# A hybrid DeltaNet and attention trunk on 8 cores: a window of 72 tokens in place of 128 behind the key and value projections

## The chip, the cores and the metric

The kernel runs on all 8 cores of one Trainium2 chip, as one program with one launch. A core works alone: nothing is exchanged between cores. The metric is the device time of the slowest core in microseconds (us). TensorE's clock has a full level of 2.4 GHz and a lower one of 1.2 GHz; the profile gives the granted clock as a share of full speed, so 1.00 is 2.4 GHz and 0.50 is 1.2 GHz, and a stretch or a core has a mean of what was granted in it.

## What is computed

512 latent tokens and 256 context tokens of 1024 features go through two layers. All is fp32. Cut to what matters here:

```python
# layer 0: bidirectional gated DeltaNet (4 heads of 128) beside attention (8 query heads, 2 key/value heads, 64 wide)
p = h @ w_in                      # keys, values, gates for all tokens; queries, output gate for latent tokens
y = concat([dn_output(o_lat, gate), attention(q, k_all, v_all)]) @ w_out
x = x + mod[2] * rms_norm(y)
h = modulate(rms_norm(x), mod[3], mod[4])
a, v = split(h @ ffn_w_up)        # conv_ffn: 1024 -> 2 x 2816
x = x + mod[5] * rms_norm((silu(dwconv(a, conv_w)) * v) @ ffn_w_down)
# layer 1: short gated convolution mixer, then the same kind of MLP
gate_b, gate_c, xt = split(h @ sc_w_in)
y = (gate_b * dwconv(gate_c * xt, conv_w)) @ sc_w_out
x = x + mod[2] * rms_norm(y)
x = x + mod[5] * rms_norm(conv_ffn(modulate(rms_norm(x), ...)))
```

The three convolutions over tokens are centred and 3 wide, so each reaches one token to either side. DeltaNet scans all tokens in both directions.

## The kernel before

Every core holds 64 tokens of the result (OWN). Keys, values and gates are computed on each core for all 768 tokens; queries and everything behind them only for a window of W = 128 latent tokens that holds the 64 and their neighbours. The arrays behind the projections are feature-major: 128 partitions of features, and the tokens of the window as columns.

The stages in order, with the profile's microseconds:

- 0 to 196: modulation vectors, norms, and the key and value projections (mm3, lines 500 to 508: weights and activations split into a high and a low part, three products, 256 or 512 tokens as columns).
- 197 to 241: queries, output gate and attention queries for the window (line 689). A weight tile of 128x128 is the stationary operand, the window's 128 tokens (hw) the moving one. Between the units stand `first_rows` (L622) and `key_products` (L649), which belong to DeltaNet's chunks of 128 and have 128 columns.
- 241 to 397: DeltaNet: inverses by blocks and the scan. Many of its products have 128x128 weights and 64 columns (turned_product L708, halves L719 and L726). `mod_columns` (L533) turns a modulation vector: 8 products of 128x128 weights by a single column each.
- 398 to 447: attention for the window: scores (L918, L919), turned probabilities (L893), values (L904 to L906).
- 447 to 842: the dense part: output projection, MLP, mixer, output projection, MLP. It reads some 100 MB of weights through a ring of 9 buffers of 1 MB (`unit`, SyncE), and all products are a 128x128 weight tile by the window: `two_tiles` (L943) with h_win or mix, and the down projection (L1009) with mid. Behind each output projection and each MLP stands `boundary`: a sum of squares over features by a product with ones (L957), root on ScalarE, reciprocal and products on VectorE, another sum of squares (L966), again root and reciprocal, then the next h_win.

TensorE's program is written by hand in this order; the other engines follow by semaphores. An fp32 product shows in the profile as two records of MATMUL, each with a record of LDWEIGHTS of its own (PEld); "x1792" for L943 with h_win is thus 896 products. All counts of records below are of such halves. Products with F32R operands (the split ones, and L904 to L906) have one record each.

Of the kernel before, what the change touches and what calls it, by code (L numbers as in the profile page):

```python
# [21 lines left out]
W = 128  # L22
EPS = 1e-6
# [53 lines left out]
def hybrid_trunk(nc, A, out):  # L77
    ctx = ExitStack()
    with ctx:
# [17 lines left out]
        xw = view(place("x_window", KC * W), "p (c t) -> p c t", t=W)  # L97
# [38 lines left out]
        hw = view(region("h_window", KC * W, 14), "p (c t) -> p c t", t=W)  # L136
# [5 lines left out]
        onorm = place("head_rstd", HEADS * W, F32, x_at + 12 * K)  # L142
# [17 lines left out]
        qT = view(region("qT", HEADS * W, 12), "p (h t) -> p h t", t=W)  # L160
        vT = view(region("vT", HEADS * ALL, 20), "p (h t) -> p h t", t=ALL)
        gT = view(region("gT", HEADS * W, 32), "p (h t) -> p h t", t=W)
        aq = view(region("aq", HEADS * W, 40), "p (h t) -> p h t", t=W)
        ak, av, ab = region("ak", ALL, 48), region("av", ALL, 51), region("ab", ALL, 54)
        cosT, sinT = region("cosT", SEQ, 58), region("sinT", SEQ, 60)
        oT = view(place("oT", HEADS * W, F32, slot_at[1]), "p (h t) -> p h t", t=W)
# [16 lines left out]
        tb = [heads(region(f"dn_tb{d}", HEADS * P, 108 + 2 * d)) for d in range(2)]  # L183
# [12 lines left out]
        PTh = [view(region(f"PTh{i}", NT * A_GROUP * W, a0, F32R), "p (n t) -> p n t", t=A_GROUP * W) for i, a0 in enumerate((88, 57))]  # L196
        PTl = [view(region(f"PTl{i}", NT * A_GROUP * W, a0, F32R), "p (n t) -> p n t", t=A_GROUP * W) for i, a0 in enumerate((100, 69))]
# [8 lines left out]
        mix = view(place("mix", KC * W, F32, x_at), "p (c t) -> p c t", t=W)  # L206
        yw = view(place("y_scaled", KC * W, F32, x_at + 4 * K), "p (c t) -> p c t", t=W)
        sq = view(place("squares", KC * W, F32, x_at + 8 * K), "p (c t) -> p c t", t=W)
        h_win = view(region("h_win", KC * W, 88), "p (c t) -> p c t", t=W)
        rs1, rs2 = region("rstd_post", W, 92), region("rstd_pre", W, 92.5)  # L210
        mid = view(region("mid", FC * W, 93), "p (c t) -> p c t", t=W)
        cv = view(region("sc_conv", KC * W, 104), "p (c t) -> p c t", t=W)
        gate = [view(region(f"gate{i}", 2 * W, 108 + i), "p (r t) -> p r t", t=W) for i in range(4)]
# [69 lines left out]
        def hyb_bank(u, stream, r):  # L283
            return bank(4 + u % 2, CTX, r * CTX) if stream == "ctx" else bank(lat_bank(2 * u + r), SEQ if u < U_SPLIT else W)

        def conv_jobs(u):

            if u < 4 or U_Q <= u < U_G:
                kind, first = (kT, 0) if u < 2 else (vT, 4) if u < 4 else (qT, 8)
                for stream in ("ctx", "lat") if u < 4 else ("lat",):  # L290
                    for r in range(2):
                        hd = 2 * ((u - U_Q if u >= U_Q else u) % 2) + r
                        cols = slice(0, W) if u > 4 else slice(0, CTX) if stream == "ctx" else slice(CTX, ALL)
                        yield stream, r, kind[:, hd, cols], hyb_bank(u, stream, r), first + hd
# [10 lines left out]

        NORM_GROUPS = [range(0, N_Q), range(N_Q, N_AK + 1)]
        STAT_BANK = (6, 7)
        NORM_COL, n_cols = [], 16 + 2 * MODS
        for e, t in enumerate(NORMS):
            NORM_COL.append(n_cols)  # L310
            n_cols += t.shape[1] // P * (1 if e < N_AQ else 2)
# [7 lines left out]
        LATE_NORMS = [(e, slice(c, c + 256)) for e in NORM_GROUPS[1] for c in range(0, NORMS[e].shape[1], 256)]  # L319
# [7 lines left out]
        def rope_table(t, e):  # L327
            return t[:, :].unsqueeze(1) if e else bh(t[:, 0:W], HEADS)

        def rope_tmp(e):  # L330
            return tmp[e][:, :].unsqueeze(1) if e else tmp[e][:, :].rearrange("p (h t) -> p h t", t=W)
# [35 lines left out]
        def gbank(g, j):  # L367

            return bank(2 * (j // 2) + g % 2, W, j % 2 * W)

        def gbank2(g, j):

            return bank(2 * j + g % 2, 2 * W)
# [5 lines left out]
        def ytile(t):  # L379

            return bank(4 + t % 2, W)
# [4 lines left out]
        def _(sp):  # L386
# [105 lines left out]
            for n in range(4):  # L492
                sp.wait_ge(sem("x_new"), 4 * 3 + n + 1)
                sp.dma_start(out[:, 2 * n * W:(2 * n + 2) * W], xw[:, 2 * n:2 * n + 2, :].rearrange("p c t -> p (c t)")).then_inc(sem("stored"), 16)
# [3 lines left out]
        def _(pe):  # L498
            mm, tr = nc.tensor.matmul, nc.tensor.transpose

# [76 lines left out]
            def norm_sums(e):  # L577
# [3 lines left out]
                for j in range(NORMS[e].shape[1] // P):  # L581
                    w = 1 if e < N_AQ else 2
                    i = mm(bank(STAT_BANK[g], w, NORM_COL[e] + w * j), norm_buf(e)[:, j * P:(j + 1) * P],  # L583
# [17 lines left out]
            def late_norm_rows(i):  # L601
# [4 lines left out]
                for j in range(2):  # L606
                    t = cols.start // P + j
                    dst = bank(7, P, 256 + j * P)
                    if e == N_Q:
                        c = NORM_COL[e] + t  # L610
                        n = mm(dst, nsm[:, c:c + 1].to_broadcast([P, P]), ident, start=True, stop=True)
                    else:
                        for half in range(2):
                            c = NORM_COL[e] + 2 * t + half
                            n = mm(dst[HD * half:HD * (half + 1)], nsm[:, c:c + 1].to_broadcast([P, HD]), ident, start=True, stop=True)
# [62 lines left out]
            for u in range(U_SPLIT, U_WOUT):  # L678
                pe.wait_ge(sem(f"q_in{u}"), 16)
                for r in range(2):  # L680
# [7 lines left out]
                    for k in range(KC):  # L688
                        i = mm(bank(lat_bank(t), W), qv[Q_SLOT[u - U_SPLIT]][:, k, r * P:(r + 1) * P], hw[:, k, :], start=k == 0, stop=k == KC - 1)  # L689
# [78 lines left out]
            def scores(k):  # L768
# [7 lines left out]
                for h in range(HEADS):  # L776
                    i = mm(bank(6, P, h * P), kT[:, h, chunk(k)], qT[:, h, :], start=True, stop=True)
# [11 lines left out]
            def outputs(k):  # L789
# [93 lines left out]
            for h in range(HEADS):  # L883
                pe.wait_ge(sem("osq"), h + 1)
                i = mm(bank(6, W, h * W), ones, tmp[h][:, 0:W], start=True, stop=True)
# [3 lines left out]
            def turn(i):  # L889
                pe.wait_ge(sem("Pn"), 2 * i + 2)  # L890
                pe.wait_ge(sem("PT"), i)
                for n in range(NT):
                    j = tr(bank(4 + n // 4, P, P * (n % 4)), prob[i % 3][:, n * P:(n + 1) * P], ident)  # L893
                j.then_inc(sem("Ptr"), 1)

            def values(g, part):
# [5 lines left out]
                b = bank(6)  # L902
# [9 lines left out]
            for i in range(A_HEADS + A_GROUP + 1):  # L912
                if i < A_HEADS:
# [4 lines left out]
                    mm(bank(b), aq[r, t, :], ak[r, 0:512], start=True, stop=True)  # L918
                    mm(bank(b + 1, CTX), aq[r, t, :], ak[r, 512:768], start=True, stop=True).then_inc(sem("sc"), 1)  # L919
# [34 lines left out]
            def square_sum(j, t):  # L954

                pe.wait_ge(sem("ysq"), KC * j + t + 1)
                return mm(bank(6, W), ones, sq[:, t, :], start=t == 0, stop=t == KC - 1)  # L957

            def boundary(j):
# [3 lines left out]
                for t in range(KC):  # L963
                    if t % 2 == 0:
                        pe.wait_ge(sem("xsq"), 4 * j + t // 2 + 1)
                    i = mm(bank(6, W, W), ones, sq[:, t, :], start=t == 0, stop=t == KC - 1)  # L966
# [69 lines left out]
        def _(act):  # L1036
# [47 lines left out]
            def deviations(g):  # L1084
                act.wait_ge(sem("nst"), NORM_GROUPS[g][-1] + 1)

                q_end = NORM_COL[N_AQ]
                for c, scale in ([(group_cols(0), 1.0)] if g == 0 else [(slice(NORM_COL[N_Q], q_end), 1.0), (slice(q_end, NORM_COL[-1]), 1.0 / HD)]):
                    i = nc.scalar.activation(nsm[:, c], bank(STAT_BANK[g])[:, c], ACT.Sqrt, scale=scale, bias=eps[:, :])
# [53 lines left out]
            def decay(k, dst, rows, again):  # L1143

                d, n = k % 2, CHUNK_ORDER[k % 2][k // 2]
                for h in range(HEADS):
                    c = 4 * d + h
                    i = nc.scalar.activation(dst[:, h, :], rows[:, h * P:(h + 1) * P], ACT.Abs, scale=-1.0,
# [84 lines left out]
            for h in range(HEADS):  # L1233
                nc.scalar.activation(tmp[h][:, 0:W], oT[:, h, :], ACT.Square).then_inc(sem("osq"), 1)
            act.wait_ge(sem("Vatr"), 2)
            nc.scalar.activation(onorm[:, :], bank(6), ACT.Sqrt, scale=1.0 / DK, bias=eps[:, :]).then_inc(sem("osd"), 1)
# [4 lines left out]
            def turn_hi(i):  # L1241
                g, t = divmod(i, A_GROUP)
                act.wait_ge(sem("Ptr"), i + 1)
                nc.scalar.activation(PTh[g][:, :, t * W:(t + 1) * W], bank(4, ALL).rearrange("p (n t) -> p n t", t=P), ACT.Copy).then_inc(sem("PTh"), 1)
# [864 lines left out]
```

## Time and profile before

| | |
|---|---|
| median of 3 runs | 827.73 us (827.57 to 864.45) |
| profiled execution, span of the slowest core (core 2) | 842.0 us |
| spans of the 8 cores in it | 825.4 to 842.0 us |
| TensorE busy, MATMUL / LDWEIGHTS | 756.5 us (90%) / 687.8 us (82%) |
| VectorE, ScalarE, GpSimd busy | 371.4, 266.1, 165.4 us |
| read from HBM | 157.30 MB, 187 GB/s over the span |

The profiled execution has no separate time beside its span: the 842.0 us run from the first to the last instruction of core 2, 14.3 us above the median of the runs. Busy shares are means over the whole span. In a row of the lines view a group has a line, an engine, an operation, out<-in, rows x columns of the weights, partitions x elements of the moving operand and its count, then busy time, mean duration of one, and the idle time before it. Records of one engine overlap, so the pace of a stream is busy time over count, not the mean duration.

### The profile page before, as it was taken

The numbers are of one execution on the slowest core, as the hardware profiler recorded it, in microseconds if no ns is written. First come the engines' busy times: TensorE is split into PE (matmuls) and PEld (weight loads), VectorE is DVE, ScalarE is ACT, GpSimd is POOL, SyncE is SP. The second block draws the span as 40 slices with busy tenths as digits, with TensorE's granted clock in tenths as the row PEclk, the third lists the DMA queues.
The fourth block names the chain that finished last, engine by engine and source line by source line (L and its number), as shares of the span: only waits on it lengthen the run. The fifth ranks groups of instructions, "written<-read, shape, count | busy, mean of one in ns | idle before, by whom it ended". The sixth has DMA issues, their size and how long they took to land.

```text
span 842.0 us, 12721 instructions; the slowest of 8 cores (825.4 to 842.0 us)
## 1 busy us (share of the span) xinstructions
PE 756.5 (90%) x5342; PEld 687.8 (82%) x5342; DVE 371.4 (44%) x776; ACT 266.1 (32%) x522; POOL 165.4 (20%) x101
## 2 busy tenths in 40 slices
PE   3889799999789888998889799999979997999996
PEld 0147689898788877897559699999969997999996
DVE  0466461457984895653571334442235203122101
ACT  2233776767552221225541411100121013111111
POOL 2000345353441247756130000000000000000000
PEclk9889976999875898999678788897888878889999
DMA  8933565286430001122548499889987994887760
GB/s 253 323 124 73 177 200 171 80 249 222 130 101 1 26 27 33 50 86 61 174 139 289 164 308 318 287 263 311 332 287 233 336 343 144 255 271 236 220 215 26
DMA packets 30440, 158.64 MB, mean 188 GB/s; under 512 B 3760, under 2 KB 4528, under 8 KB 19504
## 3 DMA queue, kind: packets, MB, share of 16 engines
q1 hardware_dynamic: 30384, 157.84, 58.5%
q8 instruction: 42, 0.69, 0.3%
q14 instruction: 14, 0.11, 0.0%
HBM read 157.30 MB, written 0.52 MB: 187 GB/s over the span
## 4 chain that ended last, share of the span: by engine, by line
PE 67%; DVE 13%; DMA 7%; ACT 5%; issue 4%; POOL 3%; SPq 1%; DVEq 0%; POOLq 0%; ACTq 0%
PE ps L943 28%; PE ps L1009 10%; PE ps L533 3%; DVE sub_prod L1556 3%; DMA mod_raw_a<-in_mod_w 3%; PE ps L541 2%; DVE blocks_inv L1559 2%; PE ps L505 2%; PE ps L506 2%; PE ps L507 2%; DMA ring<-in_sc_in 2%; DMA w_raw<-in_hyb 2%; PE ps L966 1%; PE ps L918 1%; PE ps L583 1%
## 5 line engine op out<-in xcount | busy, mean ns | idle before, releaser
L943 PE MATMUL ps<-h_win,ring 128*128 128x128 f32 x1792 | 223.8, 294 | 7.8 <-ACT h_win L1285 7.6
L943 PEld LDWEIGHTS ps<-h_win,ring 128*128 128x128 f32 x1792 | 222.9, 210 | 8.9 <-issue 8.4
L1910 POOL TENSOR_TENSOR mod_acc<-mod_acc,mod_blk 128x1024 f32<-128x1024 f32 x28 | 66.8, 2385 | 144.0 <-ACT mod_blk L1121 141.6
L1009 PE MATMUL ps<-mid,ring 128*128 128x128 f32 x704 | 87.1, 288 | 0.0
L1009 PEld LDWEIGHTS ps<-mid,ring 128*128 128x128 f32 x704 | 85.8, 204 | 0.0
L1386 DVE SCALAR_TENSOR_TENSOR gate<-ps,vec,gate 128x127 f32<-128x127 f32 x88 | 26.7, 345 | 78.1 <-ACT gate L1296 77.4
L1296 ACT ACTIVATE gate<-ps,vec 128x128 f32<-128x128 f32 x44 | 13.7, 363 | 117.5 <-PE ps L943 117.5
L1267 ACT ACTIVATE squares<-ps 128x128 f32<-128x128 f32 x32 | 8.9, 277 | 130.7 <-PE ps L1009 81.6
L1770 DVE SCALAR_TENSOR_TENSOR late_acc<-late_blk,cvec,late_acc 128x1024 f32<-128x1024 f32 x28 | 35.9, 1282 | 28.2 <-DMA late_blk<-in_mod_w 27.3
L541 PE MATMUL ps<-mod_raw_a,cvec 128*2 128x512 f32 x64 | 31.7, 653 | 11.5 <-DMA mod_raw_a<-in_mod_w 11.5
L1819 DVE RECIPROCAL rstd_post<-rstd_post 128x128 f32<-128x128 f32 x4 | 3.8, 953 | 82.8 <-ACT rstd_post L1275 82.8
L1910 POOL TENSOR_TENSOR mod_acc<-mod_acc,scan_blk 128x1024 f32<-128x1024 f32 x14 | 33.1, 2362 | 26.6 <-ACT scan_blk L1121 26.1
L541 PEld LDWEIGHTS ps<-mod_raw_a,cvec 128*2 128x2 f32 x64 | 5.5, 90 | 36.4 <-issue 32.5
L1556 DVE TENSOR_TENSOR sub_prod<-blocks_inv,blocksT 128x31 f32<-128x31 f32 (+15 forms) x62 | 33.3, 536 | 0.9
L943 PE MATMUL ps<-mix,ring 128*128 128x128 f32 x256 | 33.3, 288 | 0.0
L943 PEld LDWEIGHTS ps<-mix,ring 128*128 128x128 f32 x256 | 32.0, 204 | 0.0
L1559 DVE TENSOR_TENSOR blocks_inv<-blocks_inv,sub_prod 128x31 f32<-128x31 f32 (+15 forms) x62 | 31.0, 501 | 2.1
L1121 ACT ACTIVATE mod_blk<-mod_blk,cvec 128x1024 f32<-128x1024 f32 x28 | 31.0, 1138 | 2.3 <-DMA mod_blk<-in_mod_w 2.3
L689 PE MATMUL ps<-h_window,q_raw 128*128 128x128 f32 x192 | 24.6, 289 | 7.0 <-DVE qT L1386 7.0
L622 PE MATMUL ps<-const,dn_small 128*128 128x128 f32 x176 | 25.1, 289 | 6.0 <-DVE S L1633 5.7
L689 PEld LDWEIGHTS ps<-h_window,q_raw 128*128 128x128 f32 x192 | 23.8, 205 | 7.2 <-DVE qT L1386 7.2
L1863 DVE TENSOR_TENSOR mid<-gate,ps 128x256 f32<-128x256 f32 x22 | 9.3, 421 | 45.0 <-PE ps L943 45.0
(290 smaller groups left out, 1369.0 us busy)
## 6 DMA issues: line engine op xcount, KB each, us to landing
ring<-in_up SPq DMA_DIRECT2D x44, 1024.0 KB, 8.1
ring<-in_down SPq DMA_DIRECT2D x32, 704.0 KB, 6.1
mod_blk<-in_mod_w SPq DMA_DIRECT2D x32, 512.0 KB, 4.8
late_blk<-in_mod_w SPq DMA_DIRECT2D x32, 512.0 KB, 10.2
ring<-in_sc_in SPq DMA_DIRECT2D x12, 1024.0 KB, 20.6
mod_raw_a<-in_mod_w SPq DMA_DIRECT2D x8, 1024.0 KB, 25.0
scan_blk<-in_mod_w SPq DMA_DIRECT2D x16, 512.0 KB, 3.9
q_raw<-in_hyb SPq DMA_DIRECT2D x6, 1024.0 KB, 10.7
```

Of the source, the lines that this page charges most:

```text
L533: i = mm(bank(7, 1, 16 + MODS * layer + KC * m + c), acc[:, c * P:(c + 1) * P], ones[:, 0:1], start=True, stop=True)
L541: i = mm(bank(n)[0:2], cvec[:, k, :], mraw_a[k][:, n * SEQ:(n + 1) * SEQ], start=k == 0, stop=k == KC - 1)
L622: i = mm(bank(b, P, h * P), smallv[:, 0, n, 4 * d + h:4 * d + h + 1].to_broadcast([P, P]), C(C_TRI + d), start=True, stop=True)
L689: i = mm(bank(lat_bank(t), W), qv[Q_SLOT[u - U_SPLIT]][:, k, r * P:(r + 1) * P], hw[:, k, :], start=k == 0, stop=k == KC - 1)
L943: i = mm(dst(r), wcol(u, k, r), rhs[:, k, :], start=k == 0, stop=k == KC - 1)
L1009: i = mm(ytile(t), ring[u % RING][:, k * P:(k + 1) * P], mid[:, part * DOWN_K + k, :], start=part == 0 and k == 0, stop=part == 1 and k == ...
L1121: nc.scalar.activation((mod_place(i) if k else mod_acc[q % 2])[:, :], mod_place(i)[:, :], ACT.Copy, scale=cvec[:, k, 0:1]).then_inc(sem("m ...
L1386: return V.scalar_tensor_tensor(out=dst, in0=src, scalar=w, in1=dst, op0=ALU.mult, op1=ALU.add)
L1556: V.tensor_tensor(p, x[:, 0:j + 1, j:j + 1].to_broadcast(shape), f[:, j, j + 1:B32].unsqueeze(1).to_broadcast(shape), ALU.mult).then_inc(s ...
L1559: V.tensor_tensor(x[:, 0:j + 1, j + 1:B32], x[:, 0:j + 1, j + 1:B32], p, ALU.subtract).then_inc(sem("elim"), 1)
L1770: n = V.scalar_tensor_tensor(out=acc[:, :], in0=blk[:, :], scalar=cvec[:, k, 0:1], in1=acc[:, :], op0=ALU.mult, op1=ALU.add)
L1910: G.tensor_tensor(mod_acc[q % 2][:, :], mod_acc[q % 2][:, :], mod_place(i)[:, :], ALU.add).then_inc(sem("mod_sum"), 1)
```

## The change

The window behind the key and value projections is cut from 128 tokens to NQ = 72: the 64 of the core and, in the middle of the sequence, 4 to each side (EDGE). The first core starts at token 0. For the last core the host lays out the sequence reversed (and with it the convolution weights, the directions of the gates, and the rotary tables), so that its 64 tokens are the first of its window too, and turns its result back. All cores thus run one program on columns 0 to 71.

In the program every operand with the window as its columns gets 72 in place of 128, and the four heads lie in a bank side by side as 4 x 72. In attention the window's tokens are also partitions: scores and probabilities have 72 partitions. The norms of queries go in blocks of 96 tokens (288 = 3 x 96). The weight tiles stay 128x128. The order of instructions on the engines stays as it was; one ScalarE root and one VectorE reciprocal are added (blocks of 96 and of 128 apart), and GpSimd waits for `kg` ahead of two products near the scan's end. The chunks of DeltaNet (128) and the amount of weights read stay as they were.

```diff
 W = 128
+NQ, EDGE = 72, 4
...
-        hw = view(region("h_window", KC * W, 14), "p (c t) -> p c t", t=W)
+        hw = view(region("h_window", KC * NQ, 14), "p (c t) -> p c t", t=NQ)
...
-                        i = mm(bank(lat_bank(t), W), qv[Q_SLOT[u - U_SPLIT]][:, k, r * P:(r + 1) * P], hw[:, k, :], start=k == 0, stop=k == KC - 1)
+                        i = mm(bank(lat_bank(t), NQ), qv[Q_SLOT[u - U_SPLIT]][:, k, r * P:(r + 1) * P], hw[:, k, :], start=k == 0, stop=k == KC - 1)
...
-                    i = mm(bank(6, P, h * P), kT[:, h, chunk(k)], qT[:, h, :], start=True, stop=True)
+                    i = mm(bank(6, NQ, h * NQ), kT[:, h, chunk(k)], qT[:, h, :], start=True, stop=True)
...
-                    mm(bank(6, P, h * P), S[d][:, h, :], qg[d][:, h, :], start=True, stop=False)
-                    i = mm(bank(6, P, h * P), vnb[d][:, h, :], tb[d][:, h, :], start=False, stop=True)
+                    mm(bank(6, NQ, h * NQ), S[d][:, h, :], qg[d][:, h, 0:NQ], start=True, stop=False)
+                    i = mm(bank(6, NQ, h * NQ), vnb[d][:, h, :], tb[d][:, h, :], start=False, stop=True)
...
-                    j = tr(bank(4 + n // 4, P, P * (n % 4)), prob[i % 3][:, n * P:(n + 1) * P], ident)
+                    j = tr(bank(4 + n // 4, NQ, P * (n % 4)), prob[i % 3][0:NQ, n * P:(n + 1) * P], ident[0:NQ, 0:NQ])
...
-                b = bank(6)
+                b = bank(6, A_GROUP * NQ)
...
-                    mm(bank(b), aq[r, t, :], ak[r, 0:512], start=True, stop=True)
+                    mm(bank(b)[0:NQ], aq[r, t, :], ak[r, 0:512], start=True, stop=True)
...
-                return mm(bank(6, W), ones, sq[:, t, :], start=t == 0, stop=t == KC - 1)
+                return mm(bank(6, NQ), ones, sq[:, t, :], start=t == 0, stop=t == KC - 1)
...
-        h_win = view(region("h_win", KC * W, 88), "p (c t) -> p c t", t=W)
-        mid = view(region("mid", FC * W, 93), "p (c t) -> p c t", t=W)
+        h_win = view(region("h_win", KC * NQ, 88), "p (c t) -> p c t", t=NQ)
+        mid = view(region("mid", FC * NQ, 93), "p (c t) -> p c t", t=NQ)
...
+                        pool.wait_ge(sem("kg"), e - 1)
+                        G.tensor_tensor(qg[e % 2][:, :, 0:NQ], qg[e % 2][:, :, 0:NQ], qT[:, :, :], ALU.mult).then_inc(sem("qg"), 1)
...
 def window_start(core):
-    return min(max(OWN * core - (W - OWN) // 2, 0), SEQ - W)
+    return 0 if turned(core) else max(OWN * core - EDGE, 0)
```

(`two_tiles` and the down projection read h_win, mix and mid, so their lines are unchanged and their moving operand is 72 wide.)

## Rows read from the trace of the kernel before

**Rows 1.** The page: span, busy time of TensorE, and its 40 slices.
```profile
span 842.0 us, 12721 instructions; the slowest of 8 cores (825.4 to 842.0 us)
PE 756.5 (90%) x5342; PEld 687.8 (82%) x5342; DVE 371.4 (44%) x776; ACT 266.1 (32%) x522; POOL 165.4 (20%) x101
PE   3889799999789888998889799999979997999996
PEclk9889976999875898999678788897888878889999
```

**Rows 2.** Windows: the two halves, full-rate DMA, query stage; share and GB/s last.
```profile
core 2: us, PE busy (x) PEld busy (x) DVE busy (x) ACT busy (x) POOL busy (x), PEclk, DMA share, GB/s
0.00:447.19 447.19, 385.79 (x2399) 320.01 (x2399) 263.23 (x537) 201.19 (x339) 165.43 (x101) 0.86 0.42 131
447.19:842.00 394.81, 370.68 (x2945) 367.75 (x2943) 108.19 (x239) 64.89 (x183) 0.00 (x0) 0.88 0.78 254
651.00:693.00 42.00, 41.76 (x308) 41.40 (x307) 7.96 (x16) 3.62 (x13) 0.00 (x0) 0.81 1.00 340
196.76:241.13 44.37, 34.93 (x290) 34.55 (x289) 42.16 (x89) 29.57 (x68) 16.63 (x7) 0.92 0.44 141
```

**Rows 3.** Lines on TensorE, shapes apart: products that have the window as columns.
```profile
L943 PE MATMUL ps<-h_win,ring 128*128 128x128 f32 x1792 | 223.8, 294 | 7.8 <-ACT h_win L1285 7.6 <-DMA ring<-in_sc_in 0.2
L1009 PE MATMUL ps<-mid,ring 128*128 128x128 f32 x704 | 87.1, 288 | 0.0
L943 PE MATMUL ps<-mix,ring 128*128 128x128 f32 x256 | 33.3, 288 | 0.0
L689 PE MATMUL ps<-h_window,q_raw 128*128 128x128 f32 x192 | 24.6, 289 | 7.0 <-DVE qT L1386 7.0
```

**Rows 4.** Windows at full clock: 128 columns, 64 columns, one column.
```profile
756.00:819.00 63.00, 63.00 (x563) 63.00 (x562) 8.60 (x26) 7.62 (x24) 0.00 (x0) 0.99 0.74 233
286.71:290.33 3.62, 3.62 (x34) 3.62 (x33) 3.20 (x9) 2.58 (x3) 0.28 (x1) 1.00 0.50 145
447.19:448.88 1.69, 1.69 (x17) 1.69 (x16) 0.00 (x0) 0.59 (x1) 0.00 (x0) 1.00 1.06 330
```

**Rows 5.** Windows at the lower clock: 64 columns, then one column (L533).
```profile
262.82:269.54 6.72, 6.72 (x33) 6.72 (x33) 2.89 (x11) 0.00 (x0) 0.00 (x0) 0.50 0.01 2
674.79:680.40 5.61, 5.61 (x29) 5.61 (x29) 0.00 (x0) 0.00 (x0) 0.00 (x0) 0.51 0.96 340
```

**Rows 6.** Timeline of TensorE in 262.82:269.54: start, us.
```profile
262.82 1.81 PE L719 MATMUL ps<-dn_zs,dn_x 128*128 128x64 f32 x8
264.42 1.91 PE L726 MATMUL ps<-dn_x,dn_zs 128*128 128x64 f32 x8
266.13 1.92 PE L719 MATMUL ps<-dn_zs,dn_x 128*128 128x64 f32 x8
267.83 1.91 PE L726 MATMUL ps<-dn_x,dn_zs 128*128 128x64 f32 x8
```

**Rows 7.** Windows across the first boundary and into the MLP.
```profile
464.61:468.72 4.11, 0.88 (x7) 0.49 (x5) 2.56 (x6) 1.50 (x6) 0.00 (x0) 1.00 0.97 330
471.20:474.59 3.39, 0.87 (x6) 0.60 (x4) 2.05 (x5) 1.01 (x3) 0.00 (x0) 0.50 0.32 132
474.59:478.00 3.41, 3.41 (x16) 3.41 (x17) 1.35 (x5) 1.22 (x3) 0.00 (x0) 0.50 0.02 5
478.00:481.00 3.00, 3.00 (x18) 3.00 (x18) 0.00 (x0) 0.00 (x0) 0.00 (x0) 0.60 0.00 0
481.00:484.00 3.00, 3.00 (x29) 3.00 (x28) 1.21 (x4) 2.32 (x4) 0.00 (x0) 1.00 0.46 101
```

**Rows 8.** VectorE's reciprocals: a boundary's, and the one of 512 columns.
```profile
466.13 0.95 DVE L1819 RECIPROCAL rstd_post<-rstd_post 128x128 f32<-128x128 f32 x1 [16.52 <-ACT rstd_post L1275]
439.96 3.34 DVE L1781 RECIPROCAL head_rstd<-head_rstd 128x512 f32<-128x512 f32 x1
```

**Rows 9.** Timeline of TensorE: the last values of attention, first and last of 18.
```profile
440.10 0.79 PE L904 MATMUL ps<-PTh,Vh 128*128 128x512 f32 x1 [1.89 <-DVE PTl L1800]
440.69 0.63 PE L905 MATMUL ps<-PTl,Vh 128*128 128x512 f32 x1
441.12 0.63 PE L906 MATMUL ps<-PTh,Vl 128*128 128x512 f32 x1
...
446.96 0.39 PE L906 MATMUL ps<-PTh,Vl 128*128 128x512 f32 x1
```

**Rows 10.** The cores of the profiled execution: span and mean granted clock.
```profile
core 2: 842.0 us, clock 0.872
core 7: 825.4 us, clock 0.890
```

More of the change, by code:

```diff
@@ L317, in hybrid_trunk @@
         nsm = region("item_rstd", n_cols, 38)
-        LATE_NORMS = [(e, slice(c, c + 256)) for e in NORM_GROUPS[1] for c in range(0, NORMS[e].shape[1], 256)]
+        LATE_NORMS = [(e, slice(c, min(c + 2 * norm_block(e), NORMS[e].shape[1]))) for e in NORM_GROUPS[1]
+                      for c in range(0, NORMS[e].shape[1], 2 * norm_block(e))]
         N_ROPE = 2
@@ L580, in norm_sums @@
                 pe.wait_ge(sem("nsq"), e + 1)
[L581 removed]
+                n = norm_block(e)
+                for j in range(NORMS[e].shape[1] // n):
                     w = 1 if e < N_AQ else 2
[L583 removed]
+                    i = mm(bank(STAT_BANK[g], w, NORM_COL[e] + w * j)[0:n], norm_buf(e)[:, j * n:(j + 1) * n],
                            ones[:, 0:1] if w == 1 else const[:, C_BLK, 0:P:HD], start=True, stop=True)
@@ L884, in _ @@
                 pe.wait_ge(sem("osq"), h + 1)
-                i = mm(bank(6, W, h * W), ones, tmp[h][:, 0:W], start=True, stop=True)
+                i = mm(bank(6, NQ, h * NQ), ones, tmp[h][:, 0:NQ], start=True, stop=True)
             i.then_inc(sem("Vatr"), 1)
@@ L965, in boundary @@
                         pe.wait_ge(sem("xsq"), 4 * j + t // 2 + 1)
-                    i = mm(bank(6, W, W), ones, sq[:, t, :], start=t == 0, stop=t == KC - 1)
+                    i = mm(bank(6, NQ, NQ), ones, sq[:, t, :], start=t == 0, stop=t == KC - 1)
                 i.then_inc(sem("pre_sum"), 1)
@@ L2002, in window_start, with turned, reversed_order @@
 def window_start(core):
-    return min(max(OWN * core - (W - OWN) // 2, 0), SEQ - W)
+    return 0 if turned(core) else max(OWN * core - EDGE, 0)
+def turned(core):
+    return core == NCORES - 1
+def reversed_order(inp):
+    out = dict(inp)
+    out["x"], out["ctx"] = inp["x"][:, ::-1], inp["ctx"][:, ::-1]
+    for name in ("dn_conv_w", "sc_conv_w", "ffn_conv_w"):
+        out[name] = inp[name][:, ::-1]
+    for name in ("dn_a_log", "dn_dt_bias"):
+        out[name] = inp[name][:, ::-1]
+    w_in = inp["hyb_w_in"][0]
+    gates = w_in[:, O_ALPHA:O_ALPHA + NGATE].reshape(D_MODEL, 2, DIRS, HEADS)[:, :, ::-1].reshape(D_MODEL, NGATE)
+    out["hyb_w_in"] = np.concatenate([w_in[:, :O_ALPHA], gates, w_in[:, O_ALPHA + NGATE:]], 1)[None]
+    return out
 def constants(core):
@@ L2084, in lay_out @@
     return a
+def lay_out(inp):
+    w_in = inp["hyb_w_in"][0]
+    a = {}
+    att_q = [slice(O_AQ + (g * A_GROUP + t) * HD, O_AQ + (g * A_GROUP + t + 1) * HD) for t in range(A_GROUP) for g in range(A_KV)]
+    cols = [w_in[:, 0:O_ALPHA], w_in[:, O_AK:O_AK + UW], w_in[:, O_Q:O_AQ]] + [w_in[:, s] for s in att_q]
+    a["hyb"] = units(np.concatenate(cols, 1), KC, UW)
+    w_out = inp["hyb_w_out"][0]
+    o = HEADS * DK
+    rows = [w_out[o + (g * A_GROUP + t) * HD:o + (g * A_GROUP + t + 1) * HD] for t in range(A_GROUP) for g in range(A_KV)]
+    a["w_out"] = units(np.concatenate([w_out[:o]] + rows), KC, UW)
+    pairs = lambda u, n: u.reshape(2, n, P, -1).transpose(1, 0, 2, 3).reshape(2 * n, P, -1)
+    for f in range(2):
+        a[f"up{f}"] = np.ascontiguousarray(pairs(units(inp["ffn_w_up"][f], KC, UW), D_FF // UW))
+        a[f"down{f}"] = units(inp["ffn_w_down"][f], DOWN_K, P)
+    sc = units(inp["sc_w_in"][0], KC, UW)
+    n = D_MODEL // UW
+    a["sc_in"] = np.concatenate([pairs(sc[n:], n), sc[:n]])
+    a["sc_out"] = units(inp["sc_w_out"][0], KC, UW)
+    a["mod_w"] = np.ascontiguousarray(inp["mod_w"])
+    return a
 def kernel(**inputs):
```

166 lines of the change are left out of this document (78 added, 88 removed).

## The prediction

> **What bounds the kernel now.** I read the page first, then the windows, then TensorE's lines, and last the paces of single streams. The page shows a kernel that runs on TensorE: 90% busy with products, over 9 tenths in most slices [rows 1]. The windows split it in two [rows 2]. Up to 447 us TensorE is busy 386 of 447 us, with VectorE and ScalarE working beside it; from there to the end it is busy 370.7 of 394.8 us with 2945 records of MATMUL, nearly all of them in a dense stream. DMA is no bound there: 254 GB/s on the mean where a stretch of 42 us shows 340 GB/s. The end of the kernel is therefore set by how fast TensorE gets through 2945 records, 126 ns each (370.7 / 2945), and by 24.1 us in which it stands idle, most of it at three boundaries and at the end. The lines name the records that the change makes narrower [rows 3]: 1792 + 704 + 256 = 2752 in the dense part, 192 in the query stage.
>
> **Does a narrower product take less time?** This is the question on which all hangs, and the windows answer it [rows 4]. At full clock a stream of 128-column products goes at 63.00 / 563 = 112 ns a record. A stream of 64-column products goes at 3.62 us for 32 records (the count of 34 holds the two at the edges) = 113 ns. A stream with one column goes at 1.69 us for 16 records (17 less one at the edge), 106 ns. So the pace doesn't depend on the columns from 1 to 128; in all three rows LDWEIGHTS is busy all the time with the same count. All have 128x128 weights, and these the change leaves whole. At the lower clock it is the same at about twice the time [rows 5, 6]: 32 records of 64 columns in 6.72 us = 210 ns, 128 columns 3.41 / 16 = 213 ns [rows 7]. A record of 72 columns lies between rows that agree: 112 ns at full clock, 213 ns at the lower one. The cut in columns buys nothing on TensorE by itself.
>
> The Trainium skill, page "TensorE: Matmul & The Clock Gate", section "Back-to-back issue gap", has an isolated gap of N/2.4 + 2.5 ns, which for 72 columns is an estimate of 33 ns for one pass. Going by that term alone the stream would get faster by more than a third and DMA would bound it; the same section says that in a stream of load and product pairs both operations set the spacing, and by that, the trace agrees.
>
> **What it does to the clock.** The clock is what moves. At the first boundary TensorE is idle for most of 464.6 to 474.6, and the granted clock falls from 1.00 to 0.50 [rows 7]. Then 128-column products start. They run the first 3.41 us at 0.50 (16 records), the next 3.00 us at a mean of 0.60, and from 481 us on at 1.00. So before the change every fall is mended by the dense stream behind it. Now the stretch from 262.82 on, at 0.50, is also gapless, TensorE busy 6.72 of 6.72 us, but with 64-column products, and the clock stays at 0.50 all through [rows 5, 6]. The one-column stream of 674.79 too is gapless and has 0.51. The 64-column stream at 286.71, by contrast, entered with full clock, keeps 1.00 [rows 4]. I read from this that gapless short products keep whichever level they find, up to the next pause, while 128-column ones lift it. 72 columns lie much nearer to 64 than to 128, and I take it that they behave as the 64. Then the first boundary takes the clock to 0.50 and nothing behind it brings it back: all products of the dense part are 72 or 1 columns wide, to the end of the kernel.
>
> The same page, section "Why this matters for your kernels", advises to keep TensorE busy without a break to get full clock. By that rule alone the 72-column stream, which has no gaps, would be back at full clock behind each boundary; that is the first rival below. The gapless 64-column row at 0.50 speaks against it.
>
> **The sum, against the profiled span of 842.0 us.**
> - Dense part, records: 2944 (2945 less the tail of attention's last record) x 213 ns = 627 us, where it was 370.7.
> - Dense part, idle: 24.1 us before. The boundaries' chains on VectorE and ScalarE get shorter: a reciprocal takes 0.95 us for 128 columns and 3.34 for 512 [rows 8], 6.2 ns a column, so 0.60 for 72; seven of them save 2.4 us. The products and squares around them save by the same measure a further 1.5 us at most. 24.1 - 3.9 = 20 us.
> - Attention's end: 18 value products go from 512 to 288 columns. They take 7.1 us (440.10 to 447.2, the first 14 at 0.43 us) [rows 9]; at 288/512 of it 0.24 us each, 4.3 us, so -2.8 us.
> - Query stage: 192 records of 72 columns, between streams of 128 columns (L622, L649) that lift the clock as at 478. VectorE is busy 42.2 of 44.4 us there and TensorE waits 7.0 us for it [rows 2, 3]. If TensorE stays at the lower clock in the worst case, it costs 192 x (213 - 128) ns = +16 us; at best its narrower convolutions on VectorE give 3 us back. I take 0, near the lower end, as the 128-column streams come every 32 records.
> - The output projection ahead of the first boundary (128 records and some 14 of squares, 16 of L533): the clock is 1.00 there now. If it is in the changed kernel, these cost 158 x 100 ns = 16 us less than counted. The 288-column values that come before are a shorter run than the 512-column ones that lifted it, and 16 one-column records follow. I count none of it, and keep the 16 us for the range.
> - The scan's window products, the added root, reciprocal and waits: 16 + 16 records of 397 us; the chunks of 128 beside them set the pace. 0, within 3 us to either side.
>
> 447.2 - 2.8 + 627 + 20 = 1091 us for the span. The median of the runs lies 14.3 us under the span of 842.0. I don't carry that over in full: part of it comes from a clock that differs between cores (core 2 had 0.872, core 7 had 0.890 and 825.4 us) [rows 10], and in a tail that is at 0.50 on all cores there is no such difference; only the front keeps some. I take off 3: **1088 us**, +31%. Its own range is 1065 to 1110.
>
> **Rivals.**
> - *The 72-column stream lifts the clock as the 128-column one does* (the other side: not slower). Its place is behind the first boundary, and it decides from the level granted some 10 us behind it. For it: the stream is gapless, and 72 is more than 64. Against it: the 64-column row. Then all is 112 ns but for the falls, and a stream with fewer columns may also be spared the levels between (0.81 in 651 to 693 [rows 2]). The dense part's 126 ns a record become about 119 (half of the excess over 112 is the falls, which stay): -20 us, idle -3.9, attention -2.8; 842 - 27 = 815 for the span, 802 in terms of the median. The ring then has to bring 1 MB per 32 x 112 ns = 3.6 us, 290 GB/s, under the 340 seen, but waits of some 5 us are likely: 808 us, -2.4%, on the edge of what can be told from no change (about 2%).
> - *Only some stretches stay low.* Each boundary is a chance of its own, and late loads or a wait may shift it. If the stretch of the mixer and second output projection, or most of an MLP, is at full clock, 1000 of the 2752 records cost 100 ns less: 988 us. For it: nothing but that 72 is a little over 64. Against it: the same products stand in each stretch.
> - *The pace follows the columns after all, and DMA becomes the bound.* The dense part moves 254 GB/s x 394.8 us = 100 MB; at 340 GB/s that is 295 us, so 742, with boundaries laid bare some 760 us. Against it: three rows at one pace.
>
> **How the numbers follow.** Main case 0.88, all over 2% slower. First rival 0.07, split 0.04 faster and 0.03 within 2%. Some stretches 0.03, slower. DMA-bound 0.02, faster. That makes faster 0.06, same 0.03, slower 0.91. The range takes the main case with the terms I left open (-16 of the output projection, -3 and +16 of the query stage) and some part of the second rival: 1035 to 1115.
>
> **What would show it.** Right, if the window of the dense part shows about 650 us with PEclk near 0.50, L943 and L1009 at 213 ns a record (about 382 and 150 us busy for 1792 and 704), LDWEIGHTS as busy as MATMUL, no 0.8 levels, and DMA near 155 GB/s. The boundaries should have the shape of now. The pace step is wrong if a record at a given clock takes clearly less than 112 or 213 ns; the clock step, if PEclk is 1.00 in any stretch of the MLPs behind 480 us; the front, if the dense part starts later than 455 us.

## The result, and the profile after

The changed kernel takes 1084.74 us (median of 4 runs, 1083.43 to 1085.6); the kernel before, on the same chip, 827.65 us. The ratio is 1.310, with a 95% interval from 1.307 to 1.313. The forecast was 1088 us. In some executions the cores of a die run at a lower granted clock and take longer (the 864 us of the kernel before is one); medians are over all executions, ratios and comparisons leave these out.

The profiled execution took 1085.08 us with a span of 1083.1 on core 0. The page shows a TensorE that is even busier than before, and a granted clock (PEclk) that goes to 5 tenths near slice 15 and never comes back; before, it moved between 5 and 9 tenths and always came back [rows 1].

```profile
span 1083.1 us, 12703 instructions; the slowest of 8 cores (1076.0 to 1083.1 us)
PE 1010.7 (93%) x5332; PEld 942.2 (87%) x5332; DVE 344.9 (32%) x777; ACT 251.0 (23%) x523; POOL 162.7 (15%) x101
PEclk8989799885989965555555555555555555555555
```

The windows of core 0 answer to [rows 2] and [rows 7]: front, dense part, the end of the scan before and after the fall, and the MLP behind the first boundary.

```profile
core 0: us, PE busy (x) PEld busy (x) DVE busy (x) ACT busy (x) POOL busy (x), PEclk, DMA share, GB/s
0.00:434.83 434.83, 380.32 (x2388) 313.51 (x2389) 254.17 (x538) 196.53 (x340) 162.65 (x101) 0.84 0.43 132
434.83:1083.10 648.27, 630.39 (x2945) 628.69 (x2944) 90.78 (x239) 54.44 (x183) 0.00 (x0) 0.50 0.46 156
...
374.77:382.00 7.23, 7.23 (x68) 7.23 (x66) 2.66 (x5) 3.16 (x8) 5.78 (x5) 1.00 0.16 37
386.00:391.99 5.99, 5.99 (x29) 5.86 (x28) 0.46 (x1) 2.00 (x5) 2.34 (x1) 0.50 0.62 174
477.15:487.00 9.85, 9.85 (x46) 9.85 (x47) 1.92 (x9) 3.10 (x7) 0.00 (x0) 0.50 0.19 50
487.00:580.00 93.00, 93.00 (x437) 93.00 (x438) 17.13 (x39) 5.29 (x19) 0.00 (x0) 0.50 0.55 193
580.00:1083.10 503.10, 489.44 (x2288) 488.21 (x2287) 67.24 (x174) 38.21 (x132) 0.00 (x0) 0.50 0.44 147
```

The same 2945 records stand in the dense part, and it takes 648.3 us in place of 394.8. From 440 us on all eight cores show 0.50. TensorE has no gap for 93 us from 487 on, and the clock stays at 0.50. DMA moves 156 GB/s in it, with a share of 0.46, so it is not the bound. Three of the lines in [rows 3], now 72 columns wide:

```profile
L953 PE MATMUL ps<-h_win,ring 128*128 128x72 f32 x1792 | 383.0, 421 | 5.9 <-ACT h_win L1296 5.9
L1019 PE MATMUL ps<-mid,ring 128*128 128x72 f32 x704 | 153.1, 421 | 0.0
L699 PE MATMUL ps<-h_window,q_raw 128*128 128x72 f32 x192 | 24.8, 292 | 7.3 <-DVE qT L1397 7.3
```

383.0 / 1792 is 214 ns a record, where 223.8 / 1792 was 125. The query stage (L699) has 24.8 us in place of 24.6: there the pace is 129 ns a record at a mean clock of 0.84 (193 to 235 us), so the clock did come back between its pauses, with 128-column streams standing between.

The fall itself came earlier than I had it, at the end of the scan on all eight cores. In TensorE's timeline a stretch of the scan's end, at 1.00, ends in a short pause and then the window's own products, narrower now (L812, L813). The first rows start 0.23 us apart for two records, the last 0.42 to 0.43.

```profile
start us, us, engine line op out<-in xcount [idle before <-releaser]
382.89 0.41 PE L812 MATMUL ps<-dn_qg,S 128*128 128x72 f32 x2 [0.64 <-DVE dn_tb L1623]
383.14 0.39 PE L813 MATMUL ps<-dn_tb,dn_vn 128*128 128x72 f32 x2
383.37 0.39 PE L812 MATMUL ps<-dn_qg,S 128*128 128x72 f32 x2
...
385.51 0.67 PE L812 MATMUL ps<-dn_qg,S 128*128 128x72 f32 x2 [0.64 <-DVE oT L1630]
385.98 0.63 PE L813 MATMUL ps<-dn_tb,dn_vn 128*128 128x72 f32 x2
386.40 0.63 PE L812 MATMUL ps<-dn_qg,S 128*128 128x72 f32 x2
386.83 0.64 PE L813 MATMUL ps<-dn_tb,dn_vn 128*128 128x72 f32 x2
```

### The profile page after: what moved, and what is told of

The parts are those of the page before. It is cut to its first block, busy times and chain, and to the rows that moved or that the text cites. A ratio compares the mean times of both kernels' runs of the same rounds, so it can differ in the third digit from the quotient of the medians.

```text
span 1083.1 us, 12703 instructions; the slowest of 8 cores (1076.0 to 1083.1 us)
## 1 busy us (share of the span) xinstructions
PE 1010.7 (93%) x5332; PEld 942.2 (87%) x5332; DVE 344.9 (32%) x777; ACT 251.0 (23%) x523; POOL 162.7 (15%) x101
## 4 chain that ended last, share of the span: by engine, by line
PE 81%; DVE 9%; DMA 4%; ACT 3%; issue 2%; SPq 1%; DVEq 0%; ACTq 0%
PE ps L953 40%; PE ps L1019 14%; PE ps L541 2%; DMA mod_raw_a<-in_mod_w 2%; DVE sub_prod L1570 2%; PE ps L549 2%; DVE blocks_inv L1573 2%; PE ps L513 2%; PE ps L515 2%; PE ps L514 2%; PE ps L928 1%; PE ps L967 1%; DMA w_raw<-in_hyb 1%; PE ps L632 1%; PE ps L773 1%
## 5 line engine op out<-in xcount | busy, mean ns | idle before, releaser
L953 PE MATMUL ps<-h_win,ring 128*128 128x72 f32 x1792 | 383.0, 421 | 5.9 <-ACT h_win L1296 5.9
L953 PEld LDWEIGHTS ps<-h_win,ring 128*128 128x128 f32 x1792 | 382.5, 333 | 6.4 <-issue 6.4
L1019 PE MATMUL ps<-mid,ring 128*128 128x72 f32 x704 | 153.1, 421 | 0.0
L1019 PEld LDWEIGHTS ps<-mid,ring 128*128 128x128 f32 x704 | 151.9, 333 | 0.0
L1307 ACT ACTIVATE gate<-ps,vec 128x72 f32<-128x72 f32 x44 | 11.7, 316 | 246.2 <-PE ps L953 246.2
L1397 DVE SCALAR_TENSOR_TENSOR gate<-ps,vec,gate 128x71 f32<-128x71 f32 x88 | 21.5, 287 | 140.9 <-ACT gate L1307 140.1
L1278 ACT ACTIVATE squares<-ps 128x72 f32<-128x72 f32 x32 | 7.4, 230 | 250.7 <-PE ps L1019 159.3
L953 PE MATMUL ps<-mix,ring 128*128 128x72 f32 x256 | 57.6, 421 | 0.0
L953 PEld LDWEIGHTS ps<-mix,ring 128*128 128x128 f32 x256 | 56.3, 333 | 0.0
L699 PE MATMUL ps<-h_window,q_raw 128*128 128x72 f32 x192 | 24.8, 292 | 7.3 <-DVE qT L1397 7.3
L699 PEld LDWEIGHTS ps<-h_window,q_raw 128*128 128x128 f32 x192 | 24.5, 209 | 7.4 <-DVE qT L1397 7.4
```

The costliest lines, as they stand in the source:

```text
L699: i = mm(bank(lat_bank(t), NQ), qv[Q_SLOT[u - U_SPLIT]][:, k, r * P:(r + 1) * P], hw[:, k, :], start=k == 0, stop=k == KC - 1)
L953: i = mm(dst(r), wcol(u, k, r), rhs[:, k, :], start=k == 0, stop=k == KC - 1)
L1019: i = mm(ytile(t), ring[u % RING][:, k * P:(k + 1) * P], mid[:, part * DOWN_K + k, :], start=part == 0 and k == 0, stop=part == 1 and k == ...
```

## The experiments

They ran on another chip, on which the kernel before took 833 to 842 us; no profile of it was kept there. The absolute times that I expected were reckoned from the first chip, so I compare the dense part and paces as well. Experiments 1, 3 and 6 were executed once each and have no interval. In all of them the theory is: a record takes as long at 72 columns as at 128, and the whole loss is the clock, which a 72-column stream keeps but doesn't lift.

### 1. Lift the clock once

```diff
+            def lift(n, b=3):
+                for _ in range(n):
+                    mm(bank(b, 256), ones, C(C_ID, 2), start=True, stop=True)
...
                 i.then_inc(sem("pre_sum"), 1)
+                if j == 0:
+                    lift(9)
```

> The changed kernel with nine extra products of 256 columns (ones by the first 256 columns of const, into PSUM that nothing reads) behind the sums of the first boundary alone. Theory: 72-column products keep whatever level they find. The extra ones lift the clock, they cost up to 9 x 0.85 = 7.7 us with some 2 us of it in idle time, and then all records of the first MLP up to the one-column products of L541 in its down projection (704 + 264 = 968) take 112 ns in place of 213: -97 + 6, so about 994 us, with PEclk 1.00 from some 485 us on and 0.50 again behind that place or the second boundary. Rival: the clock follows the products at hand and 72 columns can't hold it; it falls back within some 10 us, about 1090 us. Second rival: something else of the changed kernel (the 0.50 from 385 us on) holds the clock down and nothing lifts it: 1092 us, PEclk 0.50 throughout.

Measured: 1011.18 us, 74 under the changed kernel although the kernel before is slower on this chip. The windows of its core 0: from the end of the lift to behind the one-column products, then what follows.

```profile
488.50:587.00 98.50, 98.50 (x873) 98.19 (x872) 35.15 (x76) 12.49 (x42) 0.00 (x0) 1.00 0.91 293
587.50:690.00 102.50, 98.30 (x460) 97.84 (x459) 23.71 (x48) 9.74 (x31) 0.00 (x0) 0.50 0.65 223
```

And the timeline of its TensorE around both ends (L942 are the extra products):

```profile
485.86 5.33 PE L942 MATMUL ps<-const 128*128 128x256 f32 x18
...
584.77 1.89 PE L541 MATMUL ps<-const,late_acc 128*128 128x1 f32 x16
586.52 8.93 PE L1025 MATMUL ps<-mid,ring 128*128 128x72 f32 x44
```

5.3 us of wide products buy the stretch from 491.02 to 584.77, 93.8 us at full clock with nothing but 72-column products in it; over the window, 98.50 / 873 = 113 ns a record. The 16 one-column records behind it still run at full clock (1.75 us), then the level is lost within 1 us and without a pause, and the same 72-column products go at 0.50 again. So a 72-column stream keeps full clock as it keeps 0.50, a short run of one-column products can cost it, and nothing else in the changed program holds the clock down. Both rivals fall. That the time is 1011 and not 994 has two main reasons: the lift starts at 485.9, where the MLP of the changed kernel's profile starts at 477.2, and the one-column products stand behind 132 records of the down projection (its timeline has 88 and 44) and not behind the 264 that I had counted, which is some 13 us less at full clock. Together they are more than the 17 us; the rest, some 5 us the other way, I can't place in full.

### 2. Lift it at all six places

The same `lift(9)` ahead of the first output projection, behind each boundary, and behind the two groups of one-column products (there into a bank that is free).

> The same nine extra products at six places: ahead of the first output projection, behind each of three boundaries, and behind the two groups of one-column products in the dense part. Theory: all of the dense part at full clock but for the extras themselves and the pauses: 435 + 2944 x 112 ns = 330 + 20 idle + 6 x 6 = about 820 us, TensorE at 112 ns a record, the same as the kernel before within 2%. If fewer columns also keep the clock from the level between (0.81), PEclk shows 1.00 through the MLPs. Rival (72 columns can't hold the clock): over 1100 us.

Measured: 846.76 us, ratio to the kernel before 1.011 (1.001 to 1.020), so between 0.1% and 2.0% slower. Core 0, the dense part and a stretch in the first MLP; core 7, the slowest, the dense part, the stretch in which it lost the clock, and its timeline there:

```profile
core 0: us, PE busy (x) PEld busy (x) DVE busy (x) ACT busy (x) POOL busy (x), PEclk, DMA share, GB/s
453.00:828.00 375.00, 363.31 (x3021) 357.56 (x3019) 90.20 (x235) 54.15 (x182) 0.00 (x0) 0.96 0.79 262
500.00:570.00 70.00, 70.00 (x629) 70.00 (x629) 28.74 (x60) 7.82 (x29) 0.00 (x0) 1.00 0.99 324
...
448.70:843.00 394.30, 379.42 (x3019) 373.05 (x3017) 90.13 (x235) 54.11 (x182) 0.00 (x0) 0.91 0.74 251
652.00:683.00 31.00, 31.00 (x147) 31.00 (x147) 2.42 (x5) 0.00 (x0) 0.00 (x0) 0.50 0.97 358
...
648.18 25.33 PE L957 MATMUL ps<-h_win,ring 128*128 128x72 f32 x128 [1.37 <-DMA ring<-in_sc_in]
...
683.49 6.43 PE L942 MATMUL ps<-const 128*128 128x256 f32 x18
```

629 records in 70 us are 111 ns. The loss of 257 us is gone, but for about 1%, with products that compute nothing, and so it was the clock. The number expected, 820, was too low. The front takes longer on this chip (on core 7 the first lift starts at 444.7; in the changed kernel's profile the output projection starts at 438.1). And core 7 lost the clock in the mixer: every lift worked, but a wait of 1.37 us for weights at 646.8 was followed by the fall, and the 72-column stream and the one-column products behind it ran at 0.50 for over 30 us, until the next lift. Its 128 mixer records behind that wait took 196 ns each, which alone is some 11 us. So the lifts help only where they stand. At full clock a record takes 111 ns, as with 128 columns, so the cut in columns buys nothing in pace. The extra products themselves take 33.8 us on core 7, and the total is still within 2% of the kernel before; that fits MLPs at 1.00 here, where the dense part before had 125 ns a record for L943 [rows 3]. How large a gain would be left without the extras was not measured.

### 3. The other way round: only the dense products narrowed

```diff
-                        i = mm(dst(r), wcol(u, k, r), rhs[:, k, :], start=k == 0, stop=k == KC - 1)
+                        i = mm(dst(r)[:, 0:72], wcol(u, k, r), rhs[:, k, 0:72], start=k == 0, stop=k == KC - 1)
```

(and the down projection alike; the rest is the kernel before)

> The kernel before, with the front and attention untouched (128 tokens), and only the products of the dense part (L943 and L1009) narrowed to the first 72 columns; tokens 72 to 127 are left out there, so the output isn't the reference's. Theory: the narrow dense products alone make the loss. The first output projection still starts at full clock; from the first boundary on all L943 and L1009 records take 213 ns. The squares behind them keep 128 columns, but 16 of them in a row with waits between. About 447 + 627 + 24 - 16 = 1080 us. Rival (the narrower attention or front is what puts the clock down and keeps it down): 830 us. Rival (the 128-column squares lift the clock): between 830 and 1000 us.

Measured: 1108.56 us, core 6 the slowest. Its dense part from where its clock falls for the last time, and then the first output projection of core 0:

```profile
456.00:1106.00 650.00, 627.22 (x2930) 624.67 (x2929) 108.29 (x239) 64.34 (x182) 0.00 (x0) 0.50 0.44 153
...
456.00:470.00 14.00, 11.47 (x100) 11.09 (x99) 1.89 (x4) 5.03 (x15) 0.00 (x0) 1.00 0.89 288
```

Two edited lines make the whole loss, with attention and front as before. On core 0 the first output projection ran at full clock up to the boundary, as I had expected. On core 6 it began at full clock at 456.0 and lost it 1 us later without a pause, right behind 16 one-column products (454.3 to 456.0, at 1.00), as in experiment 1. That is the 16 us I had counted on, and the slowest core sets the time; with the chip's longer front (454.3 where I had 447) it is most of the difference to the 1080 expected. The 128-column squares at the boundaries, 16 records in a row, don't lift the clock: from 470 us on all eight cores have 0.50 or 0.51.

### 4. A window of 104 tokens

```diff
-NQ, EDGE = 72, 4
+NQ, EDGE = 104, 4
...
-            return 96 if e in (N_Q, N_AQ) else P
+            return NQ if e in (N_Q, N_AQ) else P
```

> The changed kernel with a window of 104 tokens in place of 72 (and the blocks of the norms 104), weight tiles whole. Theory (pace set by the weight load, and only the clock makes the loss): 112 and 213 ns a record as in both kernels; 104 is nearer to 128, and I expect that the clock comes back behind each boundary as in the kernel before, so the time is that of the kernel before within 2%. Rival (the other parts of the change, the host's reversed core, blocks, added waits, keep the clock down, or any narrower window does): about 1085 us.

Measured: 835.68 us, ratio 0.995 (0.991 to 0.998). A boundary, and a stretch of the second MLP, on core 0:

```profile
474.00:484.30 10.30, 8.02 (x39) 7.79 (x38) 3.01 (x9) 2.11 (x5) 0.00 (x0) 0.50 0.19 78
...
710.00:820.00 110.00, 110.00 (x987) 110.00 (x987) 16.34 (x55) 14.82 (x46) 0.00 (x0) 1.00 0.68 230
```

That is within the 2% expected. At the boundary the clock falls as before, and in the MLP it is back at 1.00: on this core by 488 us, and from 500 to 580 us all eight cores have 0.98 or 1.00. The pace is 110.00 / 987 = 111 ns. All else of the change is in this kernel: the reversed core, the blocks of the norms (here 104), the added waits. They cost nothing that can be seen. So it is the width of 72 that fails to bring the clock back; where between 72 and 104 that begins was not measured.

### 5. Weight tiles in halves

```diff
-                        i = mm(dst(r), wcol(u, k, r), rhs[:, k, :], start=k == 0, stop=k == KC - 1)
+                        for c in (slice(0, HD), slice(HD, P)):
+                            i = mm(dst(r)[c], wcol(u, k, r)[:, c], rhs[:, k, :], start=k == 0, stop=k == KC - 1)
```

(and the down and query projections alike, HD = 64)

> The changed kernel with each 128x128 weight tile of the window's projections used as two tiles of 64 columns, each with its own 72-column product (twice the records). Theory of the pace: a record takes the longer of its weight load and its product; with half the weights the load takes some 58 ns (L720, 128*64) and the product's 2 x 72 columns some 60, so about 62 ns a record at full clock, 124 for a pair. Theory of the clock: TensorE's product side is then busy nearly all the time as with 128 columns, so the stream lifts the clock behind each pause: 435 + 5504 x 62 ns = 341 + 190 x 112 ns = 21 + 20 idle = 817 us, up to 850 if the level of 0.81 comes back. Rival (a record costs 112 ns whatever its weights, or the clock stays down): 435 + 5504 x 0.112 = 1070 us or more.

Measured: 788.15 us, ratio to the kernel before 0.941 (0.935 to 0.946). It is the fastest of all, 5.9% under the kernel before, and it leaves nothing out of the computation. My pace was wrong, on the good side. Core 1, its dense part and one gapless run in it:

```profile
450.30:786.00 335.70, 248.59 (x5681) 237.81 (x5680) 90.53 (x239) 54.38 (x182) 0.00 (x0) 0.85 0.88 299
501.77:505.90 4.13, 4.13 (x128) 4.07 (x127) 1.79 (x4) 0.54 (x2) 0.00 (x0) 1.00 0.99 349
```

128 records in 4.13 us are 32 ns, not 62, and a whole tile's worth (a pair) 65 ns in place of 112. TensorE now stands idle for 87 of 336 us. Its longest waits in the dense part, and the start of two runs of the first MLP, with the waits ahead of them:

```profile
PE ps L955 <- issue: 40.7, 20, 4.7
PE ps L1022 <- DMA ring<-in_down: 12.7, 7, 4.0
PE ps L955 <- DMA ring<-in_sc_in: 7.7, 4, 3.6
...
501.77 4.22 PE L955 MATMUL ps<-h_win,ring 128*64 128x72 f32 x128 [1.06 <-issue]
508.68 5.85 PE L955 MATMUL ps<-h_win,ring 128*64 128x72 f32 x127 [2.70 <-issue]
```

The largest row, 40.7 us, names no releaser. I put it down to the weights as well, by inference: a run of 128 records uses up 2 MB of the ring, two such runs took 14.1 us (501.77 to 515.87, where the next one starts), which is 297 GB/s, and the DMA share is 0.99 there. So the bound has gone over to the weights' way from HBM for much of the dense part, whose 100 MB take 295 us at 340 GB/s. The clock falls at waits here too (the mean of the dense part is 0.85), but it comes back, which whole tiles at 72 columns didn't bring about.

### 6. Both halves in the same half of the array

```diff
-                            i = mm(dst(r)[c], wcol(u, k, r)[:, c], rhs[:, k, :], start=k == 0, stop=k == KC - 1)
+                            i = mm(dst(r)[0:HD], wcol(u, k, r)[:, c], rhs[:, k, :], start=k == 0 and c.start == 0, stop=k == KC - 1 and c.start > 0)
```

> The changed kernel with halved weight tiles as in the run before, but both halves of a tile add into the same 64 output rows, so they use the same half of the array; the sums are mixed and the upper 64 rows are left out, so the output isn't the reference's. Theory (the gain of the halves beyond the shorter load comes from the two halves of the array working side by side): 60 to 62 ns a record, 5504 x 0.062 = 341 us for the dense products, about 830 us in all. Rival (a halved load alone gives 33 ns a record): the time of the run with both halves, 788 us.

Measured: 854.75 us. Core 2, a stretch of the first MLP:

```profile
500.00:600.00 100.00, 100.00 (x1567) 99.45 (x1566) 35.10 (x65) 9.36 (x35) 0.00 (x0) 1.00 0.92 298
```

100 us / 1567 = 64 ns a record at a clock of 1.00: the pace that I had first expected of the halves. So the further factor of two comes from where the output lies: with the halves on output rows 0 to 63 and 64 to 127 they go side by side, on the same rows one after the other. Whether it is the half of the array or the sum into the same rows that holds them up, this run can't tell apart. Both streams lift the clock behind the boundaries. The time in all lies over the 830 expected by more than the chip's longer front (the MLP starts at 476.4 on this core) accounts for; 5504 records at 64 ns are 352 us, 11 more than I had put.

### 7. Halves with the full window

The kernel before with the same split of its tiles, 128 columns.

> The kernel before (128 tokens) with its weight tiles used as halves of 64 columns. In the run with 72 tokens the two halves of a tile went side by side (128 records in 4.22 us, 33 ns each, 65 for a pair). Theory: what is left of a pair's time is the stream of its columns, 2 x 72 at full clock = 60 ns; with 128 columns it is 107 ns for a pair, or 54 to 56 ns a record, which is what whole tiles take (112). So no gain: within 2% of the kernel before, clock levels as there. Rival (halved tiles are faster whatever the window): some 35 to 45 ns a record and a time 4% or more under the kernel before.

Measured: 851.99 us in the one execution that can be compared, against 836 to 842 of the kernel before: no interval, but no gain. Core 4, a stretch of each MLP:

```profile
500.00:600.00 100.00, 100.00 (x1498) 99.40 (x1494) 35.98 (x63) 11.00 (x33) 0.00 (x0) 0.81 0.86 282
730.00:830.00 100.00, 100.00 (x1803) 98.83 (x1801) 16.79 (x51) 13.11 (x40) 0.00 (x0) 1.00 0.76 251
```

At full clock 55 ns a record, 111 for a pair, as a whole tile. Halves alone buy nothing, and fewer columns alone buy nothing; only together do they pay.

## Why the prediction was right, and where it was off

**The pace doesn't depend on the columns.** It held: 214 ns at 0.50 in the changed kernel, 113 at 1.00 with the clock lifted (experiment 1). What sets it is the width of the weights: with 64 weight columns and the same 72 moving ones a record falls to 64 ns (experiment 6). That this is the time of the load itself is the likely reading, as LDWEIGHTS is busy all the time with the same count, but no run separates the load from what else depends on the width.

**The clock keeps 0.50.** It held: from 440 us on no core has any other level. The rows that carried it were the gapless 64-column run at 0.50 and the one at 1.00 [rows 4 to 6], and experiment 1 shows the same two faces for 72. That 72 would behave as 64 does, and not as 128, was a choice without a row between them; experiment 4 shows that 104 behaves as 128. The rule of the Trainium skill, page "TensorE: Matmul & The Clock Gate", section "Why this matters for your kernels", to keep TensorE busy without a break for full clock, would have had it back behind each boundary; here the trace differs: 93 us without a gap stayed at 0.50. The measurement decides.

One half of the rule was too wide. I wrote that gapless short products keep whichever level they find up to the next pause. For one column that was wrong, and the trace of the kernel before already showed it. Its core 2, the last of the windows cut to the second half of a run of 48 one-column records:

```profile
672.08 8.51 PE L533 MATMUL ps<-const,late_acc 128*128 128x1 f32 x48
...
674.00:674.79 0.79, 0.79 (x7) 0.79 (x8) 0.00 (x0) 0.00 (x0) 0.00 (x0) 0.81 1.08 332
676.00:680.40 4.40, 4.40 (x22) 4.40 (x23) 0.00 (x0) 0.00 (x0) 0.00 (x0) 0.50 0.98 348
```

The run starts at 0.81 and falls to 0.50 on the way, without a pause; my row in [rows 5] began at 674.79 and so showed only the end of it. Experiments 1 and 3 show the same for 16 such records.

**Where the clock falls.** I had the first boundary as the place. It was the end of the scan, at 385 us on core 0, and attention went through at 0.50 there. On four of the eight cores (1, 4, 5 and 7) the end of attention did lift the clock, and the first output projection lost it again; core 4:

```profile
432.00:436.00 4.00, 4.00 (x34) 4.00 (x33) 1.54 (x10) 0.41 (x1) 0.00 (x0) 0.92 1.04 297
436.00:440.00 4.00, 4.00 (x22) 4.00 (x20) 0.00 (x0) 0.44 (x2) 0.00 (x0) 0.51 0.96 305
```

Its 16 one-column products run from 433.5 to 435.2, still at full clock, and the fall comes within 1 us behind them. So the 16 us that I kept open for the first output projection were not to be had. Both of my reasons for counting none of them, the shorter run of 288 columns and the one-column records behind it, played their part. Why the narrower products cost the clock at the end of the scan, no experiment isolates: the kernel before stayed at 1.00 in 384 to 398 us, with pauses of 0.87 and 0.88 us ahead of the same products where here there are two of 0.64.

**The sum.** Records 630.4 us where I had 627, idle 17.9 where I had 20, so 648.3 for 647. The front was off: the dense part starts at 434.8 us, not at 444.4. Of these 9.6 us some 3.8 are the start of the query stage (193.0 against 196.8), which the change doesn't touch and which differs between cores, and 2.9 lie between it and attention. The last 2.8 are a term that I left out and that shortens attention although the clock was at 0.50 all through it: attention took 42.8 us (391.99 to 434.83) where it was 48.5 (398.7 to 447.2), 5.6 less and not 2.8. The turned probabilities are the row that I didn't price. The timeline of the kernel before, one head at the lower clock:

```profile
410.51 2.07 PE L918 MATMUL ps<-ak,aq 64*128 64x512 f32 x2
...
413.37 1.54 PE L893 MATMUL ps<-const,prob 128*128 128x128 f32 x6
414.84 2.07 PE L918 MATMUL ps<-ak,aq 64*128 64x512 f32 x2
```

and one head of the changed kernel, also at the lower clock:

```profile
404.20 1.98 PE L928 MATMUL ps<-ak,aq 64*72 64x512 f32 x2
...
406.96 0.98 PE L903 MATMUL ps<-const,prob 72*128 72x72 f32 x6
407.87 1.98 PE L928 MATMUL ps<-ak,aq 64*72 64x512 f32 x2
```

Six turns take 0.91 us (406.96 to 407.87) where they took 1.47 (413.37 to 414.84), and a head 3.67 us where it took 4.33. **From span to run** I took 3 us off; the profiled execution was 2 us longer than its span. The two misses, -9.6 and +5, and +1.3 of the dense part, bring 1088 to the 1085 measured. The sum of the dense part is earned; that the total came within 3 us is in part luck, as the two misses go against each other and part of the first is only the difference between two cores.

**The rivals.** The lift by the stream itself, DMA as the bound, and a recovery in some stretches all fell with two rows, 487 to 580 and 580 to 1083 us, at 0.50 and with DMA shares of 0.55 and 0.44. DMA as the bound is what halved tiles do reach.

## What to carry to other kernels

Before you cut the moving operand, see what a record costs at one column: if it costs the same, the weights set the pace and the cut buys nothing. And look at what the cut does to the granted clock behind each pause; a stream may be gapless, 93% busy on the page, and run at half the clock for some 650 us. When you ask what a run of products does to the clock, read the run from its start and not from its middle. When the window gets narrow, narrow the weight tile too, and let the two parts write different output rows: the work of one record of a whole tile fell from 112 to 65 ns here, and the clock came back behind the pauses.

## What the runs showed of the hardware that I hadn't expected

- Sixteen one-column products in a row, gapless and at full clock, were followed by a fall to 0.50 within 1 us on core 0 of experiment 1, core 6 of experiment 3 and cores 1, 4, 5 and 7 of the changed kernel; on core 0 of experiment 3 the clock stayed at 1.00 behind them.
- Two products with 64 columns of weights each and outputs on rows 0 to 63 and 64 to 127 run side by side: 32 ns a record against 64 with both on the same rows.
- Six turns of probabilities at the lower clock took 0.91 us with 72 rows and columns and 1.47 us with 128, at 128 columns of weights both times; unlike the plain products, these got shorter with the window.
- In the kernels with 72 or 104 columns and whole tiles, the stretches shown of the MLPs had 1.00 or 0.50. The halves with 128 columns had 0.81 in 500 to 600 us, and the kernel before had it in 670.0 to 674.7 us (38 records in 4.70 us). The 0.81 of 651 to 693 us in [rows 2] is not that level but a mean, over stretches from 0.50 to 1.00. The kernel with 104 columns was 0.5% faster than the kernel before; how much of that is the missing level was not separated.
